# Depthwise convolution: first two tiles' taps gathered in PSUM, squares added in pairs before the variance sums, norm steps and first output tiles reordered

**Trace summary.** How to read it: one execution, slowest core, us unless ns; L and a number is a source line. 1 busy time by engine, 2 the same in 40 slices (tenths; PEclk the granted TensorE clock), 3 DMA queues, 4 the chain that set the end, 5 groups by cost and what they waited for, 6 DMA issues and landing times.

```text
span 2366.7 us, 34912 instructions
## 1 busy us (share of the span) xinstructions
PE 2309.9 (98%) x13442; PEld 1853.8 (78%) x13442; DVE 1109.2 (47%) x1870; ACT 977.0 (41%) x1655; POOL 1105.6 (47%) x952
## 2 busy tenths in 40 slices
PE   8999999999999999989999999999999999999998
PEld 6777578888867777868878888888786878888887
DVE  3445553113143887554334651652697333561562
ACT  5556652222256563444333231235665433322232
POOL 3443444544532342337525454456775625445344
PEclk9999999999999999999999999999999999999999
DMA  4211013222411220024212333222223312233232
GB/s 153 98 63 52 19 63 97 94 96 97 156 63 54 63 63 20 4 90 143 91 52 89 98 107 98 89 97 81 72 72 125 98 45 89 89 104 110 81 97 71
DMA packets 58475, 197.71 MB, mean 84 GB/s; under 512 B 6752, under 2 KB 11616, under 8 KB 57824
## 3 DMA queue, kind: packets, MB, share of 16 engines
q1 hardware_dynamic: 54000, 189.85, 24.8%
q10 hardware_dynamic: 4336, 5.96, 0.8%
HBM read 193.69 MB, written 2.10 MB: 83 GB/s over the span
## 4 chain that ended last, share of the span: by engine, by line
PE 52%; DVE 2%; POOL 1%; ACT 1%; issue 0%; DVEq 0%; POOLq 0%; ACTq 0%
PE ps L408 12%; PE ps L409 12%; PE ps L410 12%; PE ps L520 3%; PE ps L519 3%; PE ps L521 3%; PE ps L3240 1%; PE ps L3263 1%; DVE ps L3457 1%; PE ps L494 1%; PE ps L496 1%; PE ps L495 0%; POOL conv_y L3414 0%; PE ps L3470 0%; POOL w_lo L544 0%
## 5 line engine op out<-in xcount | busy, mean ns | idle before, releaser
L543 POOL TENSOR_TENSOR w_lo<-raw,w_hi 128x512 fp32r<-128x512 f32 x342 | 447.5, 1308 | 900.6 <-ACT w_hi L535 900.4
L408 PE MATMUL ps<-ahead_hi,w_hi 128*128 128x512 f32 x1216 | 478.2, 393 | 0.3 <-DVE ahead_lo L810 0.3
L410 PE MATMUL ps<-ahead_hi,w_lo 128*128 128x512 f32 x1216 | 473.3, 389 | 0.0
L409 PE MATMUL ps<-ahead_lo,w_hi 128*128 128x512 f32 x1216 | 473.2, 389 | 0.0
L544 POOL TENSOR_TENSOR w_lo<-raw,w_hi 128x512 fp32r<-128x512 f32 x342 | 451.1, 1319 | 0.0
L535 ACT ACTIVATE w_hi<-raw 128x1024 fp32r<-128x1024 f32 x342 | 353.2, 1050 | 181.2 <-PE ps L521 90.3
L823 DVE TENSOR_TENSOR x_stream<-x_stream,ps 128x512 f32<-128x512 f32 x79 | 54.3, 688 | 455.7 <-PE ps L410 270.9
L408 PEld LDWEIGHTS ps<-ahead_hi,w_hi 128*128 128x128 f32 x1216 | 228.3, 188 | 50.4 <-issue 2.4
L409 PEld LDWEIGHTS ps<-ahead_lo,w_hi 128*128 128x128 f32 x1216 | 228.3, 188 | 49.3 <-issue 2.4
L410 PEld LDWEIGHTS ps<-ahead_hi,w_lo 128*128 128x128 f32 x1216 | 228.2, 188 | 47.7
L3603 ACT ACTIVATE ffn_s<-ps 128x512 f32<-128x512 f32 x44 | 26.4, 599 | 322.2 <-DVE ps L3631 322.2
(11 more groups left out here) (499 smaller groups left out, 4536.0 us busy)
## 6 DMA issues: line engine op xcount, KB each, us to landing
raw<-in_wall SPq DMA_DIRECT2D x346, 512.0 KB, 3.6
x_stream<-in_x SPq DMA_DIRECT2D x8, 256.0 KB, 5.4
out_y<-x_stream SPq DMA_DIRECT2D x16, 128.0 KB, 1.9
lora_a<-in_lora_a ACTq DMA_DIRECT2D x1, 1280.0 KB, 11.3
dist<-in_consts SPq DMA_DIRECT2D x1, 1088.0 KB, 7.6
lora_b<-in_lora_b ACTq DMA_DIRECT2D x1, 1024.0 KB, 5.1
mem<-in_mem SPq DMA_DIRECT2D x1, 1024.0 KB, 4.7
gwb<-in_lora_b SPq DMA_DIRECT2D x1, 1024.0 KB, 7.0
```

What stands on the lines that cost most here:

```text
L408: pe.matmul(out, hi, src.hi[:, t, 0:width], start=first, stop=False)
L409: pe.matmul(out, hi, src.lo[:, t, 0:width], start=False, stop=False)
L410: return pe.matmul(out, lo, src.hi[:, t, 0:width], start=False, stop=last)
L543: e.tensor_tensor(self.w.lo[:, s, 0:512], self.raw[:, s, 0:512], as_float(self.w.hi[:, s, 0:512]), ALU.subtract)
```

**Old kernel.**

| what | value |
|---|---|
| median of three runs | 2368.12 us |
| the profiled execution's own time, and its span | 2368.39 us, 2366.7 us |
| TensorE busy | 2309.9 us (98%), 13442 matmul records |
| VectorE busy | 1109.2 us (47%) |
| ScalarE busy | 977.0 us (41%) |
| GpSimd busy | 1105.6 us (47%) |
| chain that ended last | TensorE 52%, VectorE 2%, GpSimd 1%, ScalarE 1% |
| granted TensorE clock, mean | 0.989 of full speed |
| one weight chunk: high half on ScalarE, low half on GpSimd | 1050 ns; 1308 + 1319 ns |

**Computes.**

```python
def layernorm(x, g, b):
    mu = jnp.mean(x, axis=-1, keepdims=True)
    var = jnp.mean(jnp.square(x - mu), axis=-1, keepdims=True)
    return (x - mu) * lax.rsqrt(var + 1e-5) * g + b

def conformer_conv(h, w_in, b_in, dw, dw_b, ln_g, ln_b, w_out, b_out):
    D = h.shape[-1]
    u = h @ w_in + b_in                            # 1024 -> 2048
    u = u[..., :D] * jax.nn.sigmoid(u[..., D:])
    u = causal_dwconv(u, dw) + dw_b                # 31 taps for each channel
    u = jax.nn.silu(layernorm(u, ln_g, ln_b))
    return u @ w_out + b_out

# in the block:  x = x + conformer_conv(...)
#                kv = memn @ w_kv                  # 256 tokens, 1024 -> 2048
#                x = x + cross attention of rmsnorm(x) on kv
```

**Change tried.** Tiles 0 and 1 gather VectorE's 19 taps in banks 2 and 3 by themselves (`own_step`), from the first pair on, and are added to `y` afterwards, first these taps and then TensorE's seven; tiles 2 to 7 work as before. BOUNDS is new. GpSimd adds tiles 0 to 3 of `y` for the mean, which so takes five sums, and VectorE adds the squares in pairs, so that the variance takes four. The last sums of the mean are put at step 10 instead of 11, the variance at 11 and 12 instead of 13 and 14, the root at 12 instead of 14, and the SiLU of three tiles at 14, of five at 15 (before: all at 15). The output product computes its first two tiles together, operand by operand.

```diff
@@ class Linear @@
-            for j in range(4):
+            if first_group and self.paired:
+                self.two_tiles(pe, sums)
+            for j in range(2 if first_group and self.paired else 0, 4):
...
+    def two_tiles(self, pe, sums):
+        used, lo_r = self.marks[0], self.marks[3]
+        for q in range(self.kt):
+            pe.wait_ge(self.ready.sem, self.ready(q + 1))
+            for j in range(2):
+                if q == 0:
+                    pe.wait_ge(lo_r.sem, lo_r(j + 1))
+                mm = sums(self.k.ps[:, self.bank + j, 0:self.width], j, q, 0, q == 0, q == self.kt - 1)
+                if q == self.kt - 1:
+                    mm.then_inc(used.sem, 1)
+        if self.fill is not None:
+            for j in range(2):
+                self.fill(pe, j)
@@ class Conformer @@
-    BOUNDS = (0, 0, 10, 28, 40, 58, 80, 98, 118)
+    DVE_TAPS = TAPS - PE_TAPS - POOL_TAPS
+    OWN_OPS, ALONE = 2 * (DVE_TAPS + 2), 16
+    BOUNDS = (0, 16, 32, 42, 60, 78, 98, 116, 134)
@@ inputs_pool @@
+            if f in (4, 6, 7):
+                self.mean_pool(g, {4: 1, 6: 2, 7: 3}[f])
@@ inputs_vector @@
+        if f == 0:
+            v.wait_ge(self.padz.sem, self.padz(1))
+        v.wait_ge(self.free.sem, self.free(2 * f + 2 + RING))
         self.taps_vector(v, self.BOUNDS[f], self.BOUNDS[f + 1])
 
+    def own_place(self, m, step):
+        steps, alone = self.OWN_OPS // 2, self.ALONE
+        if m == 0:
+            return step if step < alone else alone + 2 * (step - alone)
+        return alone + 2 * step + 1 if step < steps - alone else steps + step
+
+    def own_added(self, m, step):
+        at, last = self.own_place(m, step), self.DVE_TAPS + 1
+        return at + 1 - sum(1 for n in range(2) if self.own_place(n, last) < at)
+
+    def own_step(self, v, m, step):
+        k, own, y = self.k, self.k.ps[:, 2 + m, :], self.y[:, m, :]
+        t = PE_TAPS + POOL_TAPS + step
+        if step:
+            v.wait_ge(self.added.sem, self.added(self.own_added(m, step - 1)))
+        if step == 0:
+            v.tensor_scalar(own, self.u[:, m, t:t + T], self.tap(m, t), k.vec("cdw_b", m), ALU.mult, ALU.add
+                            ).then_inc(self.added.sem, 1)
+        elif step < self.DVE_TAPS:
+            v.scalar_tensor_tensor(own, self.u[:, m, t:t + T], self.tap(m, t), own, ALU.mult, ALU.add
+                                   ).then_inc(self.added.sem, 1)
+        elif step == self.DVE_TAPS:
+            v.wait_ge(self.pooled.sem, self.pooled((POOL_TAPS - 1) * (m + 1)))
+            v.tensor_tensor(y, y, own, ALU.add).then_inc(self.added.sem, 1)
+        else:
+            v.wait_ge(self.summed.sem, self.summed(m + 1))
+            v.tensor_tensor(y, y, k.ps[:, m, :], ALU.add).then_inc(self.kept.sem, 1)
@@ taps_tensor @@
         if m >= 4:
             pe.wait_ge(self.kept.sem, self.kept(m - 3))
+        elif m >= 2:
+            pe.wait_ge(self.added.sem, self.added(self.own_added(m - 2, self.DVE_TAPS)))
@@ mean_tensor @@
+        if m == 3:
+            pe.wait_ge(self.pooled_y.sem, self.pooled_y(3))
         pe.wait_ge(self.kept.sem, self.kept(max(m, 4) + 1))
-        mm = pe.matmul(self.k.ps[:, 0, :], self.k.ones[:, :], self.y[:, m, :], start=(m == 0), stop=(m == KD - 1))
+        mm = pe.matmul(self.k.ps[:, 0, :], self.k.ones[:, :], self.rt[:, :] if m == 3 else self.y[:, m, :],
+                       start=(m == 3), stop=(m == KD - 1))
...
+    def mean_pool(self, g, m):
+        g.wait_ge(self.kept.sem, self.kept(m + 1))
+        if m > 1:
+            g.wait_ge(self.pooled_y.sem, self.pooled_y(m - 1))
+        g.tensor_tensor(self.rt[:, :], self.y[:, 0, :] if m == 1 else self.rt[:, :], self.y[:, m, :], ALU.add
+                        ).then_inc(self.pooled_y.sem, 1)
...
     def variance_tensor(self, pe, m):
+        pe.wait_ge(self.sq_pairs.sem, self.sq_pairs(m + 1))
+        mm = pe.matmul(self.k.ps[:, 1, :], self.k.ones[:, :], self.sq[:, 2 * m, :], start=(m == 0), stop=(m == 3))
...
+    def square_pair(self, v, m):
         sq = self.norm[2]
-        pe.wait_ge(sq.sem, sq(m + 1))
-        mm = pe.matmul(self.k.ps[:, 1, :], self.k.ones[:, :], self.sq[:, m, :], start=(m == 0), stop=(m == KD - 1))
...
+        v.wait_ge(sq.sem, sq(2 * m + 2))
+        v.tensor_tensor(self.sq[:, 2 * m, :], self.sq[:, 2 * m, :], self.sq[:, 2 * m + 1, :], ALU.add
+                        ).then_inc(self.sq_pairs.sem, 1)
@@ memory_tensor @@
-        for m in {6: (0, 1, 2), 7: (3, 4, 5), 11: (6, 7)}.get(t, ()):
+        for m in {7: (3, 4, 5), 10: (6, 7)}.get(t, ()):
             self.mean_tensor(pe, m)
-        for m in {13: (0, 1, 2, 3), 14: (4, 5, 6, 7)}.get(t, ()):
+        for m in {11: (0,), 12: (1, 2, 3)}.get(t, ()):
             self.variance_tensor(pe, m)
@@ memory_vector @@
         for m in range(KD):
             v.scalar_tensor_tensor(y[:, m, :], k.ps[:, 0, :], -1.0 / D, y[:, m, :], ALU.mult, ALU.add).then_inc(ce.sem, 1)
+            if m in (3, 5, 7):
+                self.square_pair(v, m // 2 - 1)
+        self.square_pair(v, 3)
@@ memory_scalar @@
+        if m == 2 * KD - 1:
+            self.fed_scalar(act, 3, KD)
         self.keys.taken(act, 4, m)
-        if m == 12:
+        if m == 10:
             for n in range(KD):
                 act.wait_ge(ce.sem, ce(n + 1))
                 act.activation(self.sq[:, n, :], y[:, n, :], ACT.Square).then_inc(sq.sem, 1)
-        if m == 14:
+        if m == 12:
             act.wait_ge(va.sem, va(1))
             act.activation(self.rt[:, :], k.ps[:, 1, :], ACT.Sqrt, scale=1.0 / D, bias=k.bias[1e-5]).then_inc(rt.sem, 1)
-        if m == 15:
-            for n in range(KD):
...
+        if m == 14:
+            self.fed_scalar(act, 0, 3)
...
+    def fed_scalar(self, act, first, last):
+        n1, n2, hi = self.norm[6:9]
+        for n in range(first, last):
+            act.wait_ge(n1.sem, n1(n + 1))
+            act.activation(self.y[:, n, :], self.y[:, n, :], ACT.Silu, bias=self.k.vec("cln_b", n)).then_inc(n2.sem, 1)
+            act.wait_ge(n2.sem, n2(n + 1))
+            act.activation(self.out.hi[:, n, :], self.y[:, n, :], ACT.Copy).then_inc(hi.sem, 1)
@@ second_block @@
         out = residual(k, KD, conformer.out, tmp, bias="cb_out", gain="xattn1", ready=conformer.handed, prev=2 * KD,
-                       fill=again.kept)
+                       fill=again.kept, paired=True)
```

More of the change, by code:

```diff
@@ L343, in __init__ @@
     def __init__(self, k, m_tiles, kt, src, act=None, vector=None, pool=None, width=T, feed=None, unroll=False,
-                 norm=False, bank=0, ready=None, prev=None, fill=None, release=False, middle=None, packed=False, held=0, early=0, norm_at=0, between=None, tokens=None):
+                 norm=False, bank=0, ready=None, prev=None, fill=None, release=False, middle=None, packed=False, held=0, early=0, norm_at=0, between=None, tokens=None, paired=False):
+        self.paired = paired
         self.tokens = tokens
@@ L800, in residual @@
 def residual(k, kt, src, tmp, per=1, bias=None, squares=True, gain=None, feed=None, early=None, bank=0, ready=None, prev=None,
-             packed=False, fill=None, closing=False, interleaved=0, successor=None, joined=False):
+             packed=False, fill=None, closing=False, interleaved=0, successor=None, joined=False, paired=False):
     used, free, sq, ac = k.marks("chunk_used", "bank_free", "squared", "squares_added")
@@ L880, in residual @@
                    pool=pool if squares and not joined else None, unroll=True, feed=feed, bank=bank, ready=ready, prev=prev, packed=packed, fill=fill,
-                   held=1 if closing else 0, early=interleaved)
+                   held=1 if closing else 0, early=interleaved, paired=paired)
     stage.evicted, stage.added, stage.squared, stage.squares_made = free, ac, tmp.squared, sq
@@ L3352, in __init__ @@
         self.tap_scaled, self.pooled = k.marks("taps_scaled", "pool_taps")
+        self.pooled_y, self.sq_pairs = k.marks("conv_summed", "conv_sq_pairs")
+        k.advance(4, "conv_sq_pairs")
+        k.advance(3, "conv_summed")
         k.advance(KD * POOL_TAPS, "taps_scaled")
@@ L3365, in __init__ @@
         k.advance(1, "zeroed", "gn_mean", "gn_var", "gn_root", "gn_inverse")
-        k.advance(KD * (TAPS - PE_TAPS - POOL_TAPS), "taps_added")
+        k.advance(KD * self.DVE_TAPS + 2, "taps_added")
         k.advance(KD, "gn_centred", "gn_squared", "gn_scaled", "gn_shifted", "fed_hi", "fed")
@@ L3438, in taps_vector @@
     def taps_vector(self, v, first, last):
         k = self.k
-        for pair, n in (divmod(at, self.PAIR_OPS) for at in range(first, last)):
-            base = pair * (self.PAIR_OPS - 2)
+        for at in range(first, min(last, self.OWN_OPS)):
+            for m in range(2):
+                for step in range(self.DVE_TAPS + 2):
+                    if self.own_place(m, step) == at:
+                        self.own_step(v, m, step)
```

(26 more changed lines are left out.)

**Effect.** Run time stayed within half a per cent, up by 0.39%.

The changed kernel takes 2376.11 us (median of 7 runs, 2370.75 to 2376.95), the kernel before, in the same comparison, 2368.12 us: ratio 1.0039, 95% interval 1.003 to 1.0048. The medians lie 8.0 us apart: it is slower.

A forecast was written before the change was run, and what follows sets the result against it. TensorE (98% busy) was taken to bound the kernel; 6.0 us of sums plus 8.9 us recovered, less 6 and 1 us, gave 8 us, some 8.5 with shorter batches: 2359.6 us, range 2355.0 to 2364.5.

The forecast's parts named there:

- The taps keep pace: Input product: VectorE's taps, started early in PSUM, should end near 1790 instead of 1800.42, before the earlier mean asks.
- shorter VectorE batches ahead of the last input tiles: Input product, VectorE: shorter batches there would raise the gain from 8 us to some 8.5 us.
- The slower case: Near 2374 us if 16 dependent taps delayed the second tile's feed and GpSimd's extra additions delayed weights; chance of slower 0.05.
- The second output tile's weights: Output product: split after three feeds, ready 12.5 us after the variance against 8.4 us cover; 3.5 to 4 us idle.
- All terms but the taps: Mean to output product: 6.0 us from sums, 8.9 us recovered, less 6 for late weights and 1 for VectorE delays.
- The seven sums: Mean and variance on TensorE: five sums instead of eight and four instead of eight, saving 6.0 us.

The follow-up runs named there:

- the mended output product: The changed kernel with VectorE's batch ends moved and all eight SiLU tiles in step 15, against the kernel before: 2356.83 us, ratio 0.9958.
- the four kernels of the experiments: The changed kernel with batches moved (2361.01 us), SiLU tiles all in step 15 (2369.7), both (2356.83), or early gathering undone with SiLU tiles in step 15 (2359.18).

**Why the prediction was wrong.**

The main cause of the slower time: VectorE's new batches start a pair of tiles one batch too early. With the list of batch ends alone altered, so that operations 42, 82 and 122, the first taps of the three later pairs, each come one batch later, the changed kernel went from 1.0039 to 0.9979 of the time before, and the input product took 115.91 us instead of 129.04 us (116.92 before the change).

The forecast was 2359.6 us, in these steps:

- "The taps keep pace": VectorE had waited 10.17 us for its first taps, would start on them at once in PSUM, and so would end the last near 1790. This step failed, and so did the reading under it. The 10.17 us were a stop of the very kind that now cost time: VectorE had done the first tap of tile 0 at 1660.76 and stood in front of the first tap of tile 1 until TensorE had summed that tile. There TensorE lost nothing by it. I counted operations for each batch and took it that whatever VectorE is given it can do. From operation 42 on (tiles 2 to 7) the taps add to TensorE's partial sums, the two tiles of a pair in turn, and TensorE sums the second tile only behind the next pair of input tiles. The early start was given back while VectorE stood 7.24 and 4.60 us in front of such a tap with two input tiles behind it; the taps ended at 1805.66. TensorE lost 5.35 and 4.03 us idle and ran at half clock after each; the input product took 12.1 us longer. Nor did the early start bring the last tap forward by the ten microseconds forecast: counted from the start of the input product it ended after 165.6 us, before the change after 160.3, and with the batches moved after 159.0, with VectorE idle ahead of input tiles instead (3.20 and 9.61 us). An even spread of the work was the wrong thing to look for; the old list, with ends at 40 and 80, had the second and third pair open a batch, and the fourth begin behind the last input tile. The Trainium skill, page "PSUM — Partial Sum Buffer", section "Engine vs sequencer instructions", says that the queues of ScalarE, VectorE and GpSimd are strictly first in, first out. The trace agrees: through the 7.24 us VectorE did nothing else.
- The forecast's small plus of half a microsecond, "shorter VectorE batches ahead of the last input tiles", had the wrong sign for the same reason: the length of a batch mattered less than whether its operands were there.
- The slower case it named, 2374 us, came near the time by another mechanism: it laid the delay on the 16 dependent taps behind the first pair. These took 12.6 us (1647.48 to about 1660.1) and TensorE's wait there stayed as it was, 2.35 us against 2.25.
- The second output tile's weights come 12.5 us after the variance, 3.5 to 4 us too late, with 1.5 to 2.5 us at half clock behind. About right: the wait was 3.86 us, the matmul that waited for them started 13.7 us after the variance (1836.89 less 1820.42 + 2.74), and at a granted clock of 0.50, until 1842.6, some 2.7 us more went (an estimate from the matmuls' pitch, 0.43 us there and 0.23 us later). With the SiLU tiles kept together, so that these weights are split first, the time from the output product's start to its third tile falls by 5.5 us and the whole by 4.5 us.
- All terms but the taps summed to a gain of 8 us, this loss included. Half of it came. They lie between the first matmul of the keys and the third output tile, which took 90.59 us before and 86.69 us with the batches moved: 3.9 us less. The seven sums, put at 6.0 us, took 5.1 us off TensorE's busy time from the keys to the output product (63.90 to 58.79 us). With the batches moved, TensorE's waits for the keys' weights came to 2.8 us, where 1.3 us stood before, and the mean waited 0.4 us; the forecast's sum had nothing for these. One of GpSimd's three new additions stands ahead of the splitting of those weights, 1.30 us, and from there until the longer of the waits ended GpSimd had no idle time; no run leaves it out, so this cause is not shown. The rest stays open.

With the batches alone mended the kernel took 2361.01 us, 0.9979 of the time before: 5 of the 8.5 us forecast. With the SiLU tiles kept together as well it took 2356.83 us, 0.9958; but that takes back a loss that the forecast had accepted, so that it came near 2359.6 us is no support for the forecast's sum.

**What to carry to other kernels.**

Where an in-order engine does background work between evictions, check of each batch not only how long it is but whether each operand will be there when its turn comes; the first operation that waits holds up everything behind it, evictions too. When operations are inserted into such a list, every hand-placed boundary behind them moves: put each back on the event that it stood for. An engine that is left idle in front of the eviction (9.61 us here) is cheaper than one that is busy late.

**What the runs showed of the hardware.**

Stops of 5.35, 4.03 and 3.86 us of TensorE, with full clock ahead of each, were followed by half clock (0.50 of full, the 1.2 GHz level) for 3.4 to 5.8 us. By the matmuls' pitch that cost another 1.5 to 2.7 us each (an estimate: 0.43 us there, 0.23 us at full clock). Shorter stops did the same, though not each time: after a wait of 2.05 us for the keys' weights the clock was 0.50 from 1789 to 1791 in the changed kernel, and 1.00 after the same wait of 2.05 us with the batches moved. So the length of a stop alone does not say whether the clock falls. The 0.9 us wait of the mended output product left it at 1.00.

The low halves of the normalized tiles, on VectorE, took 0.68 us as a rule, but 1.09 and 1.82 us twice in the changed kernel, both times while GpSimd was splitting weights; before the change, with GpSimd idle there, none took over 0.694 us. In the four kernels of the experiments two of the eight took 1.09 to 1.81 us, each time beside such a split. No run isolates this.
